# Sparse attention with one order of steps for each engine instead of one for all

**Trace summary.** The page is one execution under the profiler, slowest core; times in us unless marked ns, Lnnn a source line. Parts: engine busy times, 40 slices in busy tenths (PEclk is TensorE's granted clock), DMA queues, the critical chain, the costliest instruction groups (busy, mean ns, idle before and its releaser), DMA issues.

```text
span 2532.4 us, 41913 instructions; the slowest of 8 cores (2489.8 to 2532.4 us)
## 1 busy us (share of the span) xinstructions
PE 1920.7 (76%) x13091; PEld 928.6 (37%) x13091; DVE 993.8 (39%) x1856; ACT 925.6 (37%) x1571; POOL 899.7 (36%) x1498
## 2 busy tenths in 40 slices
PE   1999999997288888725667676666644399999997
PEld 1544444443144444401222223432212155444443
DVE  0311251114144444426677665246532222252134
ACT  1221241112044444416576776356643221231111
POOL 2001251114355557525444433134453200152015
PEclk9988899998599999955787877687766699999998
DMA  9566449874667769361211124721011656434402
GB/s 172 97 113 98 86 125 146 144 136 152 148 154 178 187 169 178 86 132 38 59 40 53 41 61 92 150 48 43 32 47 63 162 101 113 84 125 105 75 17 100
DMA packets 215077, 262.91 MB, mean 104 GB/s; under 512 B 119871, under 2 KB 148292, under 8 KB 213582
## 3 DMA queue, kind: packets, MB, share of 16 engines
q0 software_dynamic: 54896, 112.75, 28.2%
q1 hardware_dynamic: 159966, 147.48, 19.5%
HBM read 302.65 MB, written 76.56 MB: 150 GB/s over the span
## 4 chain that ended last, share of the span: by engine, by line
PE 51%; issue 11%; POOL 10%; DVE 9%; DMA 8%; ACT 6%; SPq 4%; DVEq 0%; POOLq 0%; ACTq 0%
PE p_pA L653 13%; PE p_pB L659 13%; PE p_pY L705 8%; PE p_Gb L923 6%; PE p_P L1628 3%; DMA s_BIG<-w_condP 2%; DMA s_XR<-xin 2%; ACT s_JA L1647 2%; PE p_P L1561 1%; ACT s_E L1654 1%; SPq L1483 1%; POOL s_XO L397 1%; POOL s_T L1852 1%; POOL s_BS L1813 1%; POOL s_T L395 1%
## 5 line engine op out<-in xcount | busy, mean ns | idle before, releaser
L705 PE MATMUL p_pY<-s_WD,s_H 128*128 128x512 bf16 x1496 | 338.8, 389 | 15.8 <-DVE s_T L574 12.4
L558 DVE TENSOR_TENSOR s_H<-s_S,p_pB 128x512 bf16<-128x512 f32 (+1 forms) x220 | 133.5, 608 | 547.6 <-PE p_pB L659 529.9
L488 ACT ACTIVATE s_S<-p_pA 128x512 f32<-128x512 f32 (+1 forms) x220 | 117.2, 534 | 538.1 <-PE p_pA L653 538.1
L1724 DVE TENSOR_SCALAR_CACHE_REDUCE s_JD<-s_I,s_BS 128x256 bf16<-128x256 f32 (+14 forms) x270 | 235.9, 874 | 159.3 <-POOL s_BS L1818 150.1
L1647 ACT ACTIVATE s_JA<-s_I,s_BS 128x256 bf16<-128x256 f32 (+14 forms) x270 | 222.1, 822 | 146.0 <-POOL s_BS L1818 98.4
L705 PEld LDWEIGHTS p_pY<-s_WD,s_H 128*128 128x128 bf16 x1496 | 148.2, 100 | 198.3 <-issue 51.6
L1654 ACT ACTIVATE s_E<-p_P 128x1024 bf16<-128x1024 f32 x153 | 155.3, 1015 | 174.0 <-PE p_P L1565 110.5
L1561 PE MATMUL p_P<-s_NB,s_M 128*128 128x512 bf16 x272 | 109.3, 493 | 131.4 <-DVE s_M L1738 41.7
L653 PE MATMUL p_pA<-s_BIG 128*128 128x512 bf16 (+1 forms) x880 | 193.7, 367 | 8.1 <-ACT s_BIG L465 3.1
L659 PE MATMUL p_pB<-s_BIG 128*128 128x512 bf16 (+1 forms) x880 | 189.6, 361 | 0.0
L653 PE MATMUL p_pA<-s_xmT,s_RING 128*128 128x512 bf16 (+1 forms) x880 | 181.4, 349 | 6.1 <-ACT s_xmT L465 4.3
(11 more groups left out here) (203 smaller groups left out, 3015.6 us busy)
## 6 DMA issues: line engine op xcount, KB each, us to landing
s_BIG<-f1gu POOLq DMA_DIRECT2D x44, 512.0 KB, 8.5
s_RING<-f2gu POOLq DMA_DIRECT2D x44, 512.0 KB, 6.1
s_BIG<-w_condP POOLq DMA_DIRECT2D x36, 512.0 KB, 10.4
ct_scratch<-s_PO SPq DMA_DIRECT2D x40, 256.0 KB, 2.7
s_XR<-xin SPq DMA_DIRECT2D x17, 512.0 KB, 8.3
n_scratch<-s_NB SPq DMA_DIRECT2D x34, 256.0 KB, 2.2
xs_scratch<-s_XO SPq DMA_DIRECT2D x17, 512.0 KB, 3.7
s_TAB<-k_rtab SPq DMA_DIRECT2D x17, 512.0 KB, 6.5
```

Source lines behind the costliest of these rows:

```text
L488: e.activation(out=S[m % 2][:, 0:sn], in_=pA[m % 2][:, 0:sn], func=AF.Silu).then_inc(*hit(s + "_s", m))
L558: e.tensor_tensor(out=H[:, st[2], s0:s0 + sn], in0=S[m % 2][:, 0:sn], in1=pB[m % 2][:, 0:sn], op=ALU.mult).then_inc(*hit(s + "_h", m))
L705: ins = e.matmul(pY[half][:, :], lhsT=H[:, f, l0:l0 + 128], rhs=WD[:, f, half * 512:(half + 1) * 512], start=(f == 0), stop=(f == NFC - 1))
L1724: e.tensor_scalar(out=JD[:, 0:nk - na], in0=I[r % 3][:, na:nk], scalar1=BS[r % 3][:, 3:4], scalar2=None, op0=ALU.is_gt, op1=ALU.add, accum ...
```

**Old kernel.**

| | us |
|---|---|
| median of 3 runs | 2515.79 |
| lowest and highest of them | 2511.24, 2612.97 |
| the profiled execution, its own time | 2533.77 |
| span of its slowest core, the one profiled | 2532.4 |
| spans of its eight cores | 2489.8 to 2532.4 |
| TensorE busy | 1920.7 (76%) |
| VectorE, ScalarE, GpSimd busy | 993.8, 925.6, 899.7 |

**Computes.**

```python
def dsa_attend(q, iq, iw, qpos, k, v, ik, topk):
    ...
    s = jnp.einsum('bqhd,bsd->bqhs', iq.astype(F32), ik.astype(F32)) * (IDX_DH ** -0.5)
    index_score = jnp.einsum('bqh,bqhs->bqs', iw.astype(F32), jax.nn.relu(s))
    ...
    index_score = jnp.where(admissible[None], index_score, NEG)
    _, idx = lax.top_k(index_score, topk)
    ...
    p = jax.nn.softmax(logits, axis=-1)
    return jnp.einsum('bqhk,bqkhd->bqhd', p, vg.astype(F32)).astype(q.dtype)

x = post_norm(x, jnp.einsum('btm,md->btd', mixed, w_out), 1.0 + gt2, 1.0, ln2_g, ln2_b)
```

**Patch.**

`third_order` and `rounds` go. `third_tasks` writes down every step as a task with an engine, a duration in ns, a wished place (`when`) and the tasks it needs; `third_schedule` places them with a list scheduler when the program is built, and returns one list for each engine. Two tasks that were tied to others become tasks of their own: the weighing of index scores on TensorE (`D`) and the copy of the scores (`I`). SyncE's loads and stores are tasks too. The sampled keys have three buffers instead of two, the outputs of the search that nobody reads (`JA`, `JD`) two each instead of one. New code:

What changes in the emission (cut to its core):

```diff
-    units, order = third_order()
+    units, order = third_schedule()
...
-        KR = [sb("KR%d" % i, [128, 2, 2, 4, 128], BF16) for i in range(2)]
+        KR = [sb("KR%d" % i, [128, 2, 2, 4, 128], BF16) for i in range(NKR)]
...
-        JA = sb("JA", [128, 1056], BF16)
-        JD = sb("JD", [128, 1056], BF16)
+        JA = [sb("JA%d" % i, [128, 1040], BF16) for i in range(2)]
+        JD = [sb("JD%d" % i, [128, 1040], BF16) for i in range(2)]
...
         def sp(e):
             e.dma_start(out=POW2[:], in_=A["pow2"]).then_inc(*hit("c_p2", 0, 16))
-            kv = [0]
-            keys(e, kv, 2)
-            gate_rows(c, e, GB, 0, "c_gb")
-            e.dma_start(out=LNG[:], in_=A["ln2g"].partition_broadcast(128)).then_inc(*hit("c_lng", 0, 16))
-            e.dma_start(out=LNB[:], in_=A["ln2b"].partition_broadcast(128)).then_inc(*hit("c_lnb", 0, 16))
-            ikload(e, 0)
-            ikload(e, 1)
-            for st in order:
+            for st in order["SP"]:
...
+                elif k == "sk":
+                    kload(e, st[1])
+                elif k == "sv":
+                    vload(e, st[1])
...
-            for st in order:
+            for st in order["PE"]:
...
                     ins.then_inc(*hit("c_im", st[1:]))
-                    if i >= 2:
-                        weigh(x - 2)
-                    elif x >= 2 and ci > 0:
-                        weigh(x - 2)
-                elif k == "Xe":
-                    t = st[1]
-                    x = xno[(t, len(key_chunks(t)) - 1, 3)]
-                    weigh(x - 1)
-                    weigh(x)
+                elif k == "D":
+                    weigh(xno[st[1:]])
...
-            for st in order:
+            for st in order["ACT"]:
...
-            for st in order:
+            for st in order["DVE"]:
...
-            for st in order:
+            for st in order["POOL"]:
...
-                elif k == "W" and wno[st[1]] < NT - 1:
+                elif k == "K":
                     constants(e, wno[st[1]])
+                elif k == "L":
+                    affine(e, wno[st[1]])
```

More of the change, by code:

```diff
@@ L1288, in third_order @@
[L1288 to L1310, removed]
@@ L1311, in third_order @@
-    return units, order
+    tasks = {}
+    def task(engine, key, cost, when, needs=(), lag=0, pair=None):
[18 more added lines that the diff above has]
+            task("DVE", ("I", t, ci), 70 + 1.06 * n, when, [("D",) + x, ("M", TILES[r - 3]) if ci == 0 and r >= 3 else None])
@@ new lines, in third_tasks @@
+    for ci in range(4):
+        task("SP", ("ik", ci), 3000, rank[16] + 0.2 * ci - 0.8, [("X", 16, ci - 2, 3) if ci >= 2 else None])
+    for t in range(NT):
+        soon = min(rank[u] for u in TILES if u == t or t < u < 16)
+        task("SP", ("kv", t), 1500, soon + PIPE["A"] - 1.0, [("kv", t - 1) if t else None])
+    task("SP", ("gb",), 6000, PIPE["A"])
+    task("SP", ("ln",), 6000, PIPE["A"] + 0.2)
+    for sn in range(16):
[3 more added lines that the diff above has]
+        task("SP", ("sv", sn), 3000, w, [("V", g - 3) if sn >= 3 else None])
@@ new lines, in third_tasks @@
+    return units, tasks
+def third_schedule():
+    units, tasks = third_tasks()
+    done, free = {}, {"PE": 0, "ACT": 0, "DVE": 0, "POOL": 0, "SP": 0}
+    out = {e: [] for e in free}
+    waiting = {e: [] for e in free}
+    for k in tasks:
+        waiting[tasks[k][0]].append(k)
+    for e in waiting:
+        waiting[e].sort(key=lambda k: tasks[k][2])
+    turns = []
+    left = len(tasks)
+    while left:
[9 more added lines that the diff above has]
+                if any(n in tasks and n not in done for n in needs):
+                    continue
+                start = max([free[e]] + [done[n] for n in needs if n in tasks])
+                if pair is not None and len(turns) >= 2:
+                    if turns[-2] not in done:
+                        continue
+                    start = max(start, done[turns[-2]])
[16 more added lines that the diff above has]
+    return units, out
@@ L1375, in third_stage @@
         x_at = {v: k for k, v in xno.items()}
+        junk, junk_at = {}, {}
+        for e_, k_ in (("ACT", "A"), ("DVE", "C")):
+            for j, st in enumerate(st for st in order[e_] if st[0] == k_):
+                junk[st], junk_at[k_, j] = j, st[1:]
         xread = lambda x: ("c_ra" if x % 2 else "c_rv", x)
@@ L1432, in sp @@
-            c.tail_sp = lambda e: store(e, NT - 1)
+            for st in order["SP"]:
+                k = st[0]
+                if k == "il":
+                    iload(e, st[1])
+                elif k == "ik":
+                    ikload(e, st[1])
+                elif k == "kv":
+                    keys1(e, st[1])
+                elif k == "gb":
+                    gate_rows(c, e, GB, 0, "c_gb")
+                elif k == "ln":
+                    e.dma_start(out=LNG[:], in_=A["ln2g"].partition_broadcast(128)).then_inc(*hit("c_lng", 0, 16))
+                    e.dma_start(out=LNB[:], in_=A["ln2b"].partition_broadcast(128)).then_inc(*hit("c_lnb", 0, 16))
+                elif k == "q":
+                    qload(e, st[1])
+                elif k == "sk":
+                    kload(e, st[1])
+                elif k == "sv":
+                    vload(e, st[1])
+                elif k == "f":
+                    load_rows(e, st[1])
+                elif k == "sn":
+                    store_norm(e, wno[st[1]])
+                elif k == "sx":
+                    store_rows(e, wno[st[1]])
@@ L1437, in keys1, with load_rows, store_last, store_norm @@
             e.dma_start(out=V[:, t, :, 0:64], in_=c.VTS[t].rearrange("p (h d) -> p h d", d=64)).then_inc(*hit("c_kt%d" % (t // 2), ("v", t), 16))
[L1439 to L1445, removed]
+        def load_rows(e, t):
+            i = wno[t]
+            if i >= 2:
+                e.wait_ge(*at("c_res", i - 2))
+            e.dma_start(out=XR[i % 2][:], in_=rows_of(c.XS, t)).then_inc(*hit("c_xr%d" % (i % 2), i, 16))
+            if i >= 2:
+                e.wait_ge(*at("c_w", i - 2))
+            e.dma_start(out=OR[i % 2][:].rearrange("p a b -> p (a b)"), in_=c.ORS[t]).then_inc(*hit("c_or%d" % (i % 2), i, 16))
+        def store_last(e):
+            store_norm(e, NT - 1)
+            store_rows(e, NT - 1)
+        def store_norm(e, i):
             t = w_at[i]
@@ L1631, in act @@
         def act(e):
-            for st in order:
+            for st in order["ACT"]:
                 k = st[0]
-                if k == "X" and xno[st[1:]] % 2:
+                if k == "R":
                     x = xno[st[1:]]
@@ L1639, in act @@
                         e.wait_ge(*at("c_d", x - 3))
-                    e.activation(out=R[x % 3][:, :, 0:n], in_=P[turn[st] % 2][:, :, 0:n], func=AF.Relu, scale=0.125).then_inc(*hit("c_ra", x))
-                elif k == "bk":
+                    e.activation(out=R[x % 3][:, :, 0:n], in_=P[turn[("X",) + st[1:]] % 2][:, :, 0:n], func=AF.Relu, scale=0.125).then_inc(*hit("c_ra", x))
+                elif k == "A":
                     t, kk = st[1:]
@@ L1645, in act @@
                     e.wait_ge(*(at("c_th", (t, kk)) if kk else at("c_b0", t)))
[L1646 to L1647 removed]
+                    j = junk[("A", t, kk)]
+                    if j >= 2:
+                        e.wait_ge(*at("c_ca", junk_at["A", j - 2]))
+                    e.activation(out=JA[j % 2][:, 0:na], in_=I[r % 3][:, 0:na], func=AF.Sign, scale=-1.0, bias=BS[r % 3][:, 3:4],
                                  accum_out=BS[r % 3][:, 4:5]).then_inc(*hit("c_ca", (t, kk)))
[L1649 removed]
+                elif k == "E":
                     g = st[1]
@@ L1653, in act @@
                         e.wait_ge(*at("c_v", g - 4))
-                    e.activation(out=E[g % 4][:], in_=P[turn[st] % 2][:].rearrange("p a (b n) -> p (a b) n", n=128), func=AF.Exp,
+                    e.activation(out=E[g % 4][:], in_=P[turn[("Q", g)] % 2][:].rearrange("p a (b n) -> p (a b) n", n=128), func=AF.Exp,
                                  scale=0.125).then_inc(*hit("c_e", g))
-                elif k == "T":
+                elif k == "OT":
                     i = wno[st[1]]
@@ L1661, in act @@
                     e.copy(out=OT[i % 2][:], in_=Z[:]).then_inc(*hit("c_ot", i))
-                elif k == "F" and wno[st[1]] >= 1:
-                    normalise(e, wno[st[1]] - 1)
+                elif k == "N":
+                    normalise(e, wno[st[1]])
             c.tail_act = lambda e: normalise(e, NT - 1)
@@ L1680, in dve @@
                             op0=ALU.mult).then_inc(*hit("c_nb4", 0))
-            for st in order:
+            for st in order["DVE"]:
                 k = st[0]
-                if k == "X":
+                if k == "R":
                     t, ci, i = st[1:]
@@ L1686, in dve @@
                     n = key_chunks(t)[ci][1]
-                    if x % 2 == 0:
-                        e.wait_ge(*at("c_im", st[1:]))
-                        if x >= 3:
```

(39 more changed lines are left out.)

102 lines of the change are left out of this document (35 added, 67 removed).

**Estimate beforehand.** No engine is full in the changed stage, so waits at hand-overs bound it: 40 + 42 + 18 - 15 = 85 us, 2516 - 85 = 2431 us, 8 times in 10 between 2365 and 2495 us.

**After the run.** New time over old: 0.9575, so faster.

| | before | changed |
|---|---|---|
| median | 2518.55 us (4 runs) | 2410.98 us (4 runs) |
| lowest and highest | 2511.24, 2612.97 | 2405.54, 2526.74 |
| ratio to before, 95% interval | | 0.9575, 0.9538 to 0.9612 |
| profiled execution, its own time | 2533.77 | 2409.87 |
| span of core 0 | 2489.8 | 2390.1 |

The account below looks back on a forecast made before the run.

Parts of the forecast that it names:

- two terms of 82 us together: In the third stage, TensorE's waits: 40 us to go for loads and 42 us for the shared PSUM buffers.
- Masks and searches: TensorE's 41.7 us of waits for masks: 18 us to go, as threshold steps leave fixed places among copies and affine passes.
- Only waits can go: In the changed stage no engine is full and arithmetic stays the same, so only waits at hand-overs can shrink.
- Waits for the shared PSUM buffers: TensorE's waits for readers of two buffers shared by scores, attention and projection: 84.2 us, half taken, 42 us.
- Loads: TensorE's waits for cache keys (35.9) and indexer weights (20.3), 56.2 us: 40 to go through SyncE's order and third buffer.
- The table and the clock: In the new schedule, 15 us lost where the table's durations, written for one clock, miss the moving one.
- The other side: Wrong-table orders make engines wait, GpSimd above all; 3 us lost per 17 tiles, gains 30: 2537 us; over 2% slower 0.07.

**Why the prediction was right, and where its sum was wrong.**

The kernel went from 2518.55 to 2410.98 us, a ratio of 0.9575; 2431 us and faster with a chance of 0.74 had been forecast. Direction and range held. The sum had come to 85 us, and the stage gave 104.3 us on core 0, but its terms stand in the wrong places. That they add up to nearly the right time is in part luck: the term for the searches' masks was given a sixth of what holding the searches cost, and two terms of 82 us together went to waits that can shrink without any gain.

**The main cause.** The time came from threshold searches whose steps no longer stand behind unrelated work. A search is a chain of 18 steps, each of which goes from ScalarE and VectorE (two halves of a count) to GpSimd and back. In the common order its steps stood at fixed places among scores and attention units, so a count could stand behind an exponential that waited for a matmul that waited for a load: in one such place ScalarE idled 6.04 us ahead of counts that were ready, and GpSimd, which needs them, 10.13 us. With the searches alone put back to their old places, and all else of the change kept, the stage took 906.7 us, against 902.0 us before and 797.7 us with the change, and the kernel 0.9949 of the time before. With scores and attention put back to their old mutual order and only the searches free, the stage took 804.5 us. The one shows that the rest of the change does not give the gain without free searches, the other that the looser order between scores and attention is hardly needed beside them. Not shown is what the loads' new order and the own tasks for weighing and copying the scores add once the searches are free, as neither was put back alone. The mean length of a search goes with the time in these runs: 90.8 us before, 68.2 changed, 90.3 searches held, 70.1 searches free and scores and attention held. An own list for each engine is not enough, since the run with held searches had that as well; where the steps stand matters. Good durations are part of that: with one duration for all steps of an engine the searches took 74.6 us and the stage 845.1 us.

The Trainium skill says in "PSUM — Partial Sum Buffer", section "Engine vs sequencer instructions", that the queues of ScalarE, VectorE and GpSimd are strictly first in, first out. The trace agrees: in the place told above, ScalarE's count at 1586.88 us followed the exponential at 1585.96 us, though VectorE had taken its half of the same count at 1580.20 us.

**Masks and searches, 18 us taken: the step that failed by size.** The prediction named the freed searches, but priced them by TensorE's waits for masks, 41.7 us on the profiled core. These shrank on core 0 from 47.1 to 31.0 us, of which 24.4 us are one new wait near the stage's start. The waits for `M`, the mask that a search ends in, first before (3.4 us for its copy `Mn` come on top) and then changed, core 0:

```profile
PE p_P L1561 <- DVE s_M L1738: 43.7, 10, 15.3
...
PE p_P L1654 <- DVE s_M L1830: 31.0, 3, 24.4
```

They are no measure of the searches' worth: with attention put back to its old place they were 3.9 us, and the stage took 16.3 us more. By the code a late search is paid in many more places, as three score buffers and two mask buffers tie the next tiles' scores and attention to it; in which of them the time is lost was not taken apart. Holding the searches cost 109.0 us of the stage, six times the term.

**Only waits can go, TensorE's own time put at nothing: this failed too.** On core 7, where all 4798 matmul records are there, TensorE was busy 537.34 us in the stage before and 505.09 us after the change, for the same work. These 32.3 us came with the granted clock, from 0.72 to 0.77, and are in no term of the sum.

**Waits for the shared PSUM buffers, half of 84 us taken: these moved.** The 84 us were the two largest groups. On core 0 all waits for the two buffers' readers sum to 188 us before and 28 us after, which looks like far more than was forecast. But TensorE's waits for the results of the same exponentials and ReLUs rose from 11 to 170 us: 199 us before, 198 us after. With the searches put back the first kind was only 22 us as well, and the stage as long as before. The matmuls that use a result now stand sooner in the list, so the same hand-over is waited for at another instruction. The Trainium skill, "Perfetto Trace Analysis", section "Optimization Strategy", advises to find the gaps of the engine in question, to see what releases them, and to make that start sooner or finish faster. The traces here show that the readers of the two buffers, which ended more of TensorE's waits than any other cause (188 us), were not what the gain came from.

**Loads, 40 us taken.** TensorE's waits for keys and indexer weights fell from 51.9 to 14.6 us on core 0, 37 us, and those for half-mixed rows from 12.1 us to nothing, while 6.1 us for cache values came up. The size was right; that such waits can be subtracted from the time was not: with the searches put back, waits for loads were 37.0 instead of 64.0 us and the stage was no shorter. What they are worth beside free searches is not shown. The third key buffer and the second junk outputs alone took 0.5% off the old order and left the wait for keys at 35.5 us (34.4 before). The new orders without them lost about as much, and there too the wait for keys stayed small, 4.0 us.

**The table and the clock, 15 us set against.** No run measures what the table's misfit to the moving clock costs, so this term stays open. That the table's differences between steps help is shown: with one duration for each engine the stage took 845.1 us, 47 us more, nearly half of the gain.

**The other side.** Passes of 2.34 us on GpSimd between search steps were to make it slower. They stand there still, and the mean step of a search got shorter all the same, from 90.8/17 = 5.3 to 68.2/17 = 4.0 us.

**What to carry to other kernels.**

When a long chain of short steps runs across several engines beside bulk work, look first at how long one chain takes from end to end, and at what stands ahead of its steps in each engine's list. TensorE's waits for the chain's results were 47.1 us here and fell by 16.1, while putting the chain back to its old places cost 109.0 us. Test a new schedule by putting one kind of step back to its old place: two such runs, one with the chain held and one with the bulk work held, named the cause where lists of waits pointed elsewhere. Sum the waits for a buffer and for the result that frees it before calling either gone, and don't expect an added buffer to help while the load that fills it is stuck in its queue.

**What the runs showed of the hardware.**

The granted clock gave back a part that no wait shows. The same 4798 matmuls of the stage kept TensorE busy 541.43 us with the searches put back, at a granted clock of 0.72, and 506.74 us in the changed kernel, at 0.77: of the 109.0 us between these two stages 34.7 us are TensorE's own work at a higher clock, and 74.3 us are idle time. Both clocks are means over stretches at the engine's two levels, 1.2 and 2.4 GHz. On core 2 of the changed kernel the clock was 0.70 in the window from 1100 to 1200 us, where TensorE was busy 49.75 us, and 1.00 from 1900 to 2000 us, in the second feed-forward block:

```profile
1900.00:2000.00 100.00, 99.37 (x626) 52.41 (x636) 27.48 (x44) 23.58 (x53) 8.72 (x15) 1.00 0.55 99
```

Denser placing was thus paid twice here. But less idle time is not all that decides: with two key buffers and one junk output for each engine, core 5's TensorE idled 284.0 us in the stage instead of 292.2 and yet had a clock of 0.74 instead of 0.77, and 524.06 instead of 504.52 us of busy time. Why is not shown.
